# Triangular 32x32 blocks relaid by VectorE transposes instead of through DRAM, and all top-k rounds spread among the jobs of the RWKV half

## The chip, the cores and the metric

The kernel runs on 8 cores of one Trainium2 chip. Each core computes 64 of the 512 output tokens with its own copy of the inputs, and no core talks to another. The metric is the device time of the slowest core, in microseconds (us); before the change three runs gave 408.34, 426.7 and 429.79 us.

Names of the engines: PE is TensorE, ACT is ScalarE, DVE is VectorE, POOL is GpSimd, SP is SyncE (here it only issues DMAs).

## The reference, cut to what matters

One layer of a hybrid block. A normalised input of 528 tokens (16 learned ones and 512) is projected once, and the columns feed two halves that run side by side: attention over selected keys, and an RWKV-7 recurrence. Their outputs are joined, and a gated ConvFFN follows.

```python
h = layer_norm(h, ln_in_g, ln_in_b)
p = h @ w_in[l]
ya = sparse_indexed_attention(p[..., :A_COLS], ...)
yb = rwkv7_time_mix(p[..., A_COLS:], ...)
mix = jnp.concatenate([ya, yb], axis=-1) @ w_out[l]
h = layer_norm(ALPHA * h + mix, ln1_g[l], ln1_b[l])
ffn = conv_ffn(h, w_ffn_up[l], conv_w[l], conv_b[l], w_ffn_down[l])
h = layer_norm(ALPHA * h + ffn, ln2_g[l], ln2_b[l])
...
# in the attention: an index score, its top 132 keys (topk = min(256, T // 4)), softmax over those
rel = jax.nn.relu(jnp.einsum('bqhd,bsd->bqhs', qi_b, k_idx))
score = jnp.einsum('bqhs,bqh->bqs', rel, wi_b)
_, sel = lax.top_k(score, topk)
...
# in the RWKV half: one step per token
def step(S, inp):
    r_t, w_t, k_t, v_t, av_t, bv_t = inp
    sa = jnp.einsum('bhvk,bhk->bhv', S, av_t)
    S = S * w_t[:, :, None, :] + sa[..., None] * bv_t[:, :, None, :] + v_t[..., None] * k_t[:, :, None, :]
    return S, jnp.einsum('bhvk,bhk->bhv', S, r_t)
```

## The kernel before, in words

The recurrence is computed in chunks of 64 tokens: a short first chunk, and eight more, taken in pairs 1 to 4. For each chunk and head the steps inside it form a unit lower triangular system of 64 rows. It is cut into two diagonal blocks of 32 by 32 and one below them. The 128 diagonal blocks of the four pairs (4 row groups, 4 pairs, 8 heads: `NBLK`) are inverted at once, one block to a partition: tile `Ni` holds them as 1024 numbers per partition, `Xi` their inverses, and column `j` after column `j` is eliminated by a product and a sum (L1322, L1324) on DVE for the first 9 columns of a row and on POOL for the rest.

The blocks are made in another layout: `N` has the 32 rows of a block on 32 partitions, so that PE can take them as weights. Before the change SP moves them: 8 DMAs from `N` to DRAM (`blocks_in`), one from there to `Ni`; and after the inversion one from `Xi` to DRAM (`blocks_out`) and 8 back into `N`. The semaphores `inverses0` and `inverses1` tell PE that pairs 1, 2 and 3, 4 are back.

The order of the work is a list written by a small planner, `MIXERS`. Every engine walks the same list and issues its own part of each job, in order, so a step that waits holds all later ones of its engine. The jobs that matter here:

- `ix` (8): PE multiplies index queries and keys, ACT applies relu, DVE adds the weighted sum into `SC` (L1219). Two `relu` buffers, so ACT waits for DVE.
- `invb`: DVE copies `Ni` to `Xi` and sets the diagonal to 1 (L1309, L1310). `inv` (10 pieces): the elimination.
- `top` (17 rounds, 132 keys): DVE takes the 8 largest scores of each row (L1228) and marks them as taken (L1231). Rounds form a chain on DVE alone.
- for each pair `p`: `tk` transposes, `ka` makes a triangle, then `u0`, `nu`, `u` solve (PE, ACT; PE, DVE; PE, ACT), then `kx`, `qg`, `hy` and the states `zy`.
- attention per head: `S` (PE; DVE adds the bias and takes the maximum, L1339, L1341), `E` (ACT exponential), `V` (DVE), `T`, `O` (PE, ACT). `S_0` on DVE needs all 17 rounds.

`merged(a, b)` mixes two lists so that the sums of `WEIGHT` advance in proportion. Before the change 6 rounds (`EARLY_TOP`) stand ahead of the merged list, right behind the jobs `ka_2`, `bo` and `br`; the other 11 are at the head of the list that is merged with the solves. PE's results go to four PSUM slots in turn, and a job waits until the one four places ahead of it has been read out.

After `O_7` come the output projection `mix`, the norm, and the FFN, whose weights SP streams through a ring of 33 places of 512 KB in SBUF (`LATE_RAW`). The places `raw_inv` overlay `Xi`, so they are loaded after the inversion.

Of the kernel before, what the change touches and what calls it, by code (L numbers as in the profile page):

```python
# [101 lines left out]
SENT = [(1, 2), (3, 4)]  # L102

# [33 lines left out]
EARLY_TOP = 6  # L137
# [50 lines left out]
NO_SLOT = ("rd", "invb", "sq", "th", "top", "scan", "pow", "ft", "inv0", "inv", "V", "E")  # L188
# [95 lines left out]
def layer(nc, x_rows, real, far, ln_in_g, ln_in_b, w_in, q_norm_g, w_uq, kv_norm_g, w_ukv, w_iq,  # L284
# [3 lines left out]
    with ExitStack() as ctx:  # L288
# [236 lines left out]
        def _(sp):  # L525
# [72 lines left out]
            def blocks_of(dram, q, pairs):  # L598
                lo = (q * OUT_PAIR + pairs[0] - 1) * HEADS
                return dram[lo:lo + len(pairs) * HEADS].rearrange("n s t -> s n t")  # L600

            def blocks_at(q, pairs):
                cols = slice(BLK * (q % 2), BLK * (q % 2 + 1))
                return N[BLK * q:BLK * (q + 1), pairs[0]:pairs[-1] + 1, :, cols].rearrange("s p i t -> s (p i) t")
# [489 lines left out]
        def _(dve):  # L1094
# [217 lines left out]
            def invert(piece):  # L1312
# [6 lines left out]
                for j in INV_PIECES[piece]:  # L1319
# [5 lines left out]
                    if j < BLK - 2:  # L1325
                        then(last)
                    else:
                        last.then_inc(s("inverted"), 1)
# [82 lines left out]
            def inverse_norms():  # L1411
# [87 lines left out]
        def _(pe):  # L1499
# [459 lines left out]
```

## Time and profile before

| | us |
|---|---|
| three runs | 408.34, 426.7, 429.79 |
| median | 426.7 |
| span of the profiled execution, slowest core | 406.1 |
| spans of its 8 cores | 397.4 to 406.1 |
| time of the profiled execution, taken as the lowest run (the span and 2.2 around it) | 408.3 |
| PE busy | 335.4 (83%) |
| DVE busy | 210.3 (52%) |
| ACT busy | 126.5 (31%) |
| POOL busy | 80.2 (20%) |
| DMA, mean over the span | 145 GB/s |

The profile shows one execution, on its slowest core. Shares of a whole span mix stages with different limits, so the stages are read one by one. From 155 to 182 us the blocks are inverted, from 182 to 284 us solves, rounds and attention run mixed, and from 284 us on come the projection and the FFN. The median of the three runs is 18.4 us above the profiled execution.

### The profile page before, as it was taken

Reading aid. Unit: us, or ns where it says so; the run is one execution under the profiler, and the core shown is the slowest. Engines: PE = TensorE matmul, PEld = TensorE weight load, DVE = VectorE, ACT = ScalarE, POOL = GpSimd, SP = SyncE. Lnnn points to the kernel's source line nnn. Section 1 sums busy time; section 2 is a strip of 40 time slices with the busy share of each in tenths; the row PEclk is TensorE's granted clock in tenths of the full one; section 3 lists DMA queues with packets and bytes.
Section 4 is the critical chain, followed back from the end, with each engine's and each line's share of the span. In section 5 each row is a group of like instructions: output and inputs, shape, how many; then the busy total and the mean of one; then the engine's idle time right before and its main releaser. Section 6 shows DMA issues by size and latency. Waiting matters only on the chain.

```text
span 406.1 us, 7020 instructions; the slowest of 8 cores (397.4 to 406.1 us)
## 1 busy us (share of the span) xinstructions
PE 335.4 (83%) x2880; PEld 230.8 (57%) x2880; DVE 210.3 (52%) x361; ACT 126.5 (31%) x224; POOL 80.2 (20%) x134
## 2 busy tenths in 40 slices
PE   0139999989599989971697998999958999999981
PEld 0139999763299948641575787899313333445320
DVE  2889221599853595989898654321431020033105
ACT  1564445890343335441115453222100020101010
POOL 5678112014300488800000000000010000000001
PEclk9999999998989996995555998555995999999997
DMA  7952932004903104914400008500899999999000
GB/s 204 223 140 56 233 92 66 2 0 133 277 34 54 53 13 140 317 65 115 172 2 0 3 2 280 190 2 5 213 303 322 350 310 334 329 351 371 12 0 26
DMA packets 40147, 58.82 MB, mean 145 GB/s; under 512 B 13198, under 2 KB 26659, under 8 KB 40117
## 3 DMA queue, kind: packets, MB, share of 16 engines
q1 hardware_dynamic: 39605, 56.68, 46.2%
q10 hardware_dynamic: 368, 1.18, 0.9%
q0 software_dynamic: 144, 0.52, 0.4%
q8 instruction: 23, 0.38, 0.4%
q14 instruction: 7, 0.06, 0.1%
HBM read 56.92 MB, written 1.33 MB: 143 GB/s over the span
## 4 chain that ended last, share of the span: by engine, by line
PE 41%; issue 27%; DVE 17%; ACT 5%; DMA 5%; POOL 4%; POOLq 0%; SPq 0%; DVEq 0%; ACTq 0%
PE slot L1510 33%; PE slot L1589 4%; DVE SC L1231 3%; DVE m L1228 2%; DMA w_raw<-w_in 2%; DMA xin<-x_rows 2%; DVE Xi L1324 2%; PE slot L1709 2%; DVE ptmp L1322 2%; POOL h_tok L710 2%; POOL mv L699 2%; PE slot L1623 2%; DVE TOK L1352 1%; DVE kiT L1198 1%; DVE tKv L1208 1%
## 5 line engine op out<-in xcount | busy, mean ns | idle before, releaser
L699 POOL TENSOR_TENSOR mv<-mv,mhalf 128x1 f32<-128x1 f32 (+2 forms) x7 | 9.6, 1376 | 231.8 <-DVE mv L1110 231.8
L1510 PE MATMUL slot<-hT_hi,w_hi 128*128 128x264 f32 x176 | 52.7, 299 | 0.0
L1510 PE MATMUL slot<-hT_hi,w_lo 128*128 128x264 f32 x176 | 51.7, 294 | 0.0
L1510 PE MATMUL slot<-hT_lo,w_hi 128*128 128x264 f32 x176 | 51.7, 294 | 0.0
L1510 PEld LDWEIGHTS slot<-hT_hi,w_hi 128*128 128x128 f32 x176 | 35.0, 199 | 0.8 <-ACT csig L872 0.4
L1510 PEld LDWEIGHTS slot<-hT_lo,w_hi 128*128 128x128 f32 x176 | 35.0, 199 | 0.0
L1510 PEld LDWEIGHTS slot<-hT_hi,w_lo 128*128 128x128 f32 x176 | 34.9, 198 | 0.0
L1510 PE MATMUL slot<-TOK,N 32*32 32x64 f32 x352 | 21.5, 270 | 14.0 <-issue 9.8
L1543 PE MATMUL slot<-ident,h_tok 128*128 128x128 f32 (+1 forms) x32 | 7.2, 406 | 25.6 <-POOL h_tok L710 25.6
L1510 PEld LDWEIGHTS slot<-TOK,N 32*32 32x32 f32 x352 | 17.7, 141 | 15.3 <-issue 14.8
L1475 DVE TENSOR_TENSOR tap_terms<-slot,parT 128x512 f32<-128x512 f32 (+1 forms) x6 | 3.6, 641 | 37.7 <-PE slot L1905 37.7
L487 DVE TENSOR_TENSOR w_lo<-w_raw,w_hi 128x1024 fp32r<-128x1024 f32 x9 | 12.8, 1420 | 17.9 <-ACT w_hi L834 17.7
L1543 PEld LDWEIGHTS slot<-ident,h_tok 128*128 128x128 f32 (+1 forms) x32 | 5.8, 224 | 26.6 <-issue 17.6
L1028 ACT ACTIVATE TOK<-slot 32x512 f32<-32x512 f32 x15 | 8.8, 588 | 34.3 <-PE slot L1510 34.3
L1448 DVE SCALAR_TENSOR_TENSOR h_own<-h_own,slot 66x1024 f32<-66x1024 f32 x2 | 2.4, 1218 | 28.0 <-PE slot L1510 19.8
L904 ACT ACTIVATE praw<-slot,parT 128x528 f32<-128x528 f32 x9 | 6.3, 701 | 34.0 <-PE slot L1510 34.0
L1623 PE MATMUL slot<-w_raw,h_win 128*68 128x512 f32 (+1 forms) x32 | 14.2, 595 | 2.9 <-DVE Aa L1247 2.1
L834 ACT ACTIVATE w_hi<-w_raw 128x1024 fp32r<-128x1024 f32 x11 | 11.6, 1052 | 15.5 <-DMA w_raw<-w_in 15.5
L748 POOL TENSOR_TENSOR Aa<-Aa,Pp 128x576 f32<-128x576 f32 x4 | 7.3, 1814 | 28.4 <-ACT Pp L987 19.4
L1510 PE MATMUL slot<-diag,Pb 66*128 66x66 f32 (+2 forms) x80 | 12.7, 326 | 0.0
L819 ACT ACTIVATE g_rows<-slot 66x1024 f32<-66x1024 f32 (+1 forms) x3 | 2.8, 949 | 31.4 <-PE slot L1589 31.4
L1510 PE MATMUL slot<-kT,qT 64*66 64x512 f32 (+1 forms) x32 | 12.5, 520 | 0.0
(309 smaller groups left out, 768.6 us busy)
## 6 DMA issues: line engine op xcount, KB each, us to landing
w_raw<-w_in SPq DMA_DIRECT2D x11, 512.0 KB, 5.5
raw_keys<-w_ffn_up SPq DMA_DIRECT2D x9, 512.0 KB, 8.9
raw_keys<-w_ffn_up SPq DMA_DIRECT2D x9, 384.0 KB, 11.9
raw_pairs<-w_ffn_up SPq DMA_DIRECT2D x6, 512.0 KB, 10.3
raw_pairs<-w_ffn_down SPq DMA_DIRECT2D x6, 512.0 KB, 13.9
raw_parts<-w_ffn_down SPq DMA_DIRECT2D x6, 512.0 KB, 16.0
raw_parts<-w_ffn_up SPq DMA_DIRECT2D x5, 512.0 KB, 19.4
w_raw<-w_in SPq DMA_DIRECT2D x8, 256.0 KB, 3.0
```

Source lines behind the costliest of these rows:

```text
L487: eng.tensor_tensor(lo, raw_weights(u), hi, ALU.subtract).then_inc(s("low_pool" if u in POOL_UNITS else "low"), 1)
L699: pool.tensor_tensor(mv[0:r, k, 3:4], mv[0:r, k, 2:3], mhalf[0:r, :], ALU.pow).then_inc(s("rstd"), 1)
L710: pool.tensor_tensor(v, v, xin[0:ROWS[i], i, :], ALU.add).then_inc(s("normed"), 1)
L834: A(weight_parts(u)[0], raw_weights(u), ACT.Copy).then_inc(s("high"), 1)
L1028: last = A(of_all(rows, p, 1), by_head(job, rows), ACT.Copy)
L1228: then(V.max(best[:, 0, :], sc))
L1231: then(V.match_replace(sc, best[:, int(taken < 8), :], sc, TAKEN))
L1322: then(V.tensor_tensor(new, N3[:, j + 1:BLK, j:j + 1].to_broadcast([r, w, c]), X3[:, j:j + 1, 0:c].to_broadcast([r, w, c]), ALU.mult))
L1510: last = pe.matmul(dst, a, b, start=n == 0, stop=n == len(pairs) - 1)
L1543: last = pe.transpose(slot(job)[:, P * k:P * k + r], token_rows(i)[:, P * k:P * (k + 1)], ident[0:r, 0:r])
L1589: last = pe.matmul(slot(job)[0:WIN, cols], a, raw_weights(u)[:, cols], start=start, stop=stop)
L1623: last = pe.matmul(slot(job)[0:WB, cols], h_win[:, k, :], w[:, cols], start=k == 0, stop=k == KT_D - 1)
```

## The change

The blocks go from `N` to `Ni` by three DVE instructions that transpose squares of 32 by 32: one for all four row groups (right for two of them), and two more for the row groups whose block lies in the other half of the columns. The inverses go back by a fourth, in a new job `invd` at the end of the inversion stage, behind `ka_2`, `bo` and `br`. It writes over `Ni`, now also named `XD`, and PE takes its weights of `u0` and `u` from `XD`. The 18 DMAs and both DRAM tensors are gone. `EARLY_TOP` is 0: all 17 rounds are in the merged list. `raw_inv` has 2 places, not 3, so the ring has 32.

```diff
-EARLY_TOP = 6
+EARLY_TOP = 0
...
-    steps += merged(merged(first_pairs, all_of("kp") + all_of("vp", 3)), inversion)
+    steps += merged(merged(first_pairs, all_of("kp") + all_of("vp", 3)), inversion) + [("invd",)]
...
-RAW_PARTS, RAW_INV, RAW_KEYS, RAW_NORM, RAW_PAIRS, RAW_VALUES = 2 * RING, 3, 9, 2, 6, 3
+RAW_PARTS, RAW_INV, RAW_KEYS, RAW_NORM, RAW_PAIRS, RAW_VALUES = 2 * RING, 2, 9, 2, 6, 3
...
+        Ni = Ni[:, 512:]
+        XD = Ni.rearrange("p (n t) -> p n t", t=BLK)
...
-            for pairs in SENT:
-                evacuated(sp, f"ba_{pairs[-1]}")
-                for q in range(4):
-                    sp.dma_start(blocks_of(blocks_in, q, pairs), blocks_at(q, pairs)).then_inc(s("blocks_sent"), 16)
-            sp.wait_ge(s("blocks_sent"), 64 * len(SENT))
-            sp.dma_start(Ni[0:NBLK, :], blocks_in.rearrange("n s t -> n (s t)")).then_inc(s("blocks_here"), 16)
...
-            sp.wait_ge(s("inverted"), 1)
-            sp.wait_ge(s("inverted_pool"), 1)
-            sp.dma_start(blocks_out.rearrange("n s t -> n (s t)"), Xi[0:NBLK, :]).then_inc(s("inverses_out"), 16)
-            sp.wait_ge(s("inverses_out"), 16)
-            for n, pairs in enumerate(SENT):
-                for q in range(4):
-                    sp.dma_start(blocks_at(q, pairs), blocks_of(blocks_out, q, pairs)).then_inc(s(f"inverses{n}"), 16)
-
+            sp.wait_ge(s("inverses"), 1)
             load_units(RAW + RAW_PARTS, RAW_INV)
...
+            def blocks_by_row(rows, col):
+
+                src = N[rows, 1:OUT_PAIR + 1, :, col:col + BLK].rearrange("s p i t -> s t (p i)")
+                return V.transpose(Ni[rows, :].rearrange("n (s t) -> n t s", t=BLK), src)
+
             def begin_inverses():
 
-                dve.wait_ge(s("blocks_here"), 16)
+                for p in range(1, OUT_PAIR + 1):
+                    evacuated(dve, f"ba_{p}")
+                then(blocks_by_row(slice(0, P), 0))
+                blocks_by_row(slice(BLK, 2 * BLK), BLK)
+                then(blocks_by_row(slice(3 * BLK, P), BLK))
                 then(V.tensor_copy(Xi[0:NBLK, :], Ni[0:NBLK, :]))
...
+            def inverses_by_step():
+
+                dve.wait_ge(s("inverted_pool"), 1)
+                V.transpose(XD.rearrange("s n t -> s t n"), Xi.rearrange("n (s t) -> n t s", t=BLK)).then_inc(s("inverses"), 1)
...
-                pe.wait_ge(s(f"inverses{n}"), 64)
+                pe.wait_ge(s("inverses"), 1)
...
-                on_both(job, p, lambda c, i: N[second(c), p, i, BLK:CH], second, second)
+                on_both(job, p, lambda c, i: XD[second(c), HEADS * (p - 1) + i, :], second, second)
```

On DVE, before the change, the copy that starts the inversion follows the index keys (`kiT`) and stands ahead of the norm of the values and the eight index sums:

```order
L1204 TENSOR_SCALAR kiT<-kiT,parT 64x528 [waits vector_step]
L1309 COPY Xi<-Ni 128x1024 [waits blocks_here]
L1310 MEMSET Xi 128x32 [waits vector_step]
L1208 RECIPROCAL tKv<-tKv 128x528 [waits slot1_emptied]
L1219 SCALAR_TENSOR_TENSOR SC<-relu,wix,SC 66x528 [waits slot3_emptied]
```

At the same place now (lines of the changed kernel):

```order
L1182 TENSOR_SCALAR kiT<-kiT,parT 64x528 [waits vector_step]
L1287 STREAM_TRANSPOSE Ni<-N 128x32x32 [waits slot0_emptied,slot2_emptied,slot3_emptied,slot1_emptied]
L1287 STREAM_TRANSPOSE Ni<-N 32x32x32 [waits vector_step]
L1287 STREAM_TRANSPOSE Ni<-N 32x32x32
L1296 COPY Xi<-Ni 128x1024 [waits vector_step]
L1297 MEMSET Xi 128x32 [waits vector_step]
L1186 RECIPROCAL tKv<-tKv 128x528 [waits slot1_emptied]
```

Three transposes now stand ahead of the copy, and everything behind it is three instructions later. On DVE at the end of the inversion, before, from `ka_2` (KA), `bo` (BONUS) and `br` (MR) to the first round; seven rounds come ahead of the sum of `nu_1` (TOK):

```order
L1284 TENSOR_TENSOR KA<-slot,mask 128x512 [waits slot2_written,slot3_written]
L1276 TENSOR_TENSOR BONUS<-VY,slot 128x264 [waits slot0_written,shifted]
L1284 TENSOR_TENSOR MR<-slot,mask 64x8x2 [waits slot1_written]
L1284 TENSOR_TENSOR MR<-slot,mask 64x8x2
L1284 TENSOR_TENSOR MR<-slot,mask 64x512 x2
L1228 MAX m<-SC 66x8 [waits index_sum]
L1231 MATCH_REPLACE SC<-m,SC 66x528 [waits vector_step]
```

The same place now, to the sum of `nu_1`:

```order
L1262 TENSOR_TENSOR KA<-slot,mask 128x512 [waits slot2_written,slot3_written,vector_step]
L1254 TENSOR_TENSOR BONUS<-VY,slot 128x264 [waits slot0_written,shifted]
L1262 TENSOR_TENSOR MR<-slot,mask 64x8x2 [waits slot1_written]
L1262 TENSOR_TENSOR MR<-slot,mask 64x8x2
L1262 TENSOR_TENSOR MR<-slot,mask 64x512 x2
L1317 STREAM_TRANSPOSE Ni<-Xi 128x32x32 [waits inverted_pool]
L1206 MAX m<-SC 66x8 [waits index_sum]
L1209 MATCH_REPLACE SC<-m,SC 66x528 [waits vector_step]
L1341 TENSOR_TENSOR TOK<-TOK,slot 32x4x128 [waits slot3_written,vector_step]
L1341 TENSOR_TENSOR TOK<-TOK,slot 32x4x128
```

One transpose and one round stand ahead of `nu_1`, where there were seven rounds. The 17 rounds now end behind `zy_2`, where they ended ahead of `zy_1`. On PE around the first products of attention (`kT,qT` is `S`, `Z,GT` is `zy`, `TOK,N` or `TOK,Ni` of 32x64 is `u_2`), before:

```order
L1510 MATMUL slot<-Z,GT 64x64 [waits state,slot3_emptied,slot2_emptied]
L1510 MATMUL slot<-Z,GT 64x64 x7
L1510 MATMUL slot<-kT,qT 66x512 [waits slot3_emptied]
L1510 MATMUL slot<-kT,qT 66x16
L1510 MATMUL slot<-TOK,N 32x64 [waits slot0_emptied]
L1510 MATMUL slot<-TOK,N 32x64 x15
L1510 MATMUL slot<-kT,qT 66x512 [waits slot1_emptied]
L1510 MATMUL slot<-kT,qT 66x16
```

and now:

```order
L1499 MATMUL slot<-Z,GT 64x64 [waits state,slot3_emptied,slot2_emptied]
L1499 MATMUL slot<-Z,GT 64x64 x7
L1499 MATMUL slot<-TOK,Ni 32x64 [waits slot0_emptied,slot3_emptied]
L1499 MATMUL slot<-TOK,Ni 32x64 x15
L1499 MATMUL slot<-Z,GT 64x64 [waits state,slot3_emptied,slot0_emptied]
L1499 MATMUL slot<-Z,GT 64x64 x7
L1698 MATMUL slot<-ident,Aa 128x128 [waits prepped,shifted,decayed,slot1_emptied]
```

`S_0` has moved behind `u_2`, `zy_2` and the first half of `tk_3`, `S_1` and `S_2` behind `ka_3` and `kx_2`.

## Rows read from the trace of the kernel before

**Rows 1.** Spans of two cores and their mean granted TensorE clock

```profile
core 2: 397.6 us, clock 0.887
core 3: 406.1 us, clock 0.873
```

**Rows 2.** Stretches of core 3: us, busy us (instructions) by engine, granted clock, DMA

```profile
180.00:190.00 10.00, 0.25 (x6) 0.28 (x8) 9.37 (x28) 0.00 (x0) 0.00 (x0) 0.66 0.37 91
230.00:240.00 10.00, 10.00 (x187) 8.69 (x186) 6.42 (x14) 5.57 (x18) 0.00 (x0) 1.00 0.02 4
```

**Rows 3.** The same for one stretch of core 3 and of core 2

```profile
274.00:282.00 8.00, 8.00 (x93) 7.48 (x93) 0.95 (x4) 1.72 (x8) 0.00 (x0) 0.50 0.01 2
274.00:282.00 8.00, 8.00 (x32) 4.38 (x32) 3.38 (x6) 2.52 (x5) 0.00 (x0) 0.82 0.60 229
```

**Rows 4.** Timeline around the inversion's start: start, us, instruction [idle before]

```profile
144.30 0.55 DVE L1204 TENSOR_SCALAR kiT<-kiT,parT 64x528 f32<-64x528 f32 x1
144.77 0.68 DVE L1309 COPY Xi<-Ni 128x1024 f32<-128x1024 f32 x1
149.68 6.35 DVE L1219 SCALAR_TENSOR_TENSOR SC<-relu,wix,SC 66x528 f32<-66x528 f32 x8
151.12 2.66 PE L1510 MATMUL slot<-kiT,qiT 64*66 64x512 f32 x8 [1.12 <-ACT relu L819]
161.80 0.68 DVE L1284 TENSOR_TENSOR KA<-slot,mask 64x512 f32<-64x512 f32 x1 [4.01 <-PE slot L1510]
```

**Rows 5.** Groups of DVE by form: total us, mean ns, idle

```profile
L1309 DVE COPY Xi<-Ni 128x1024 f32<-128x1024 f32 x1 | 0.7, 677 | 0.0
L1324 DVE TENSOR_TENSOR Xi<-Xi,ptmp 128x30 f32<-128x30 f32 x1 | 0.2, 214 | 0.0
L1324 DVE TENSOR_TENSOR Xi<-Xi,ptmp 128x36 f32<-128x36 f32 x1 | 0.2, 198 | 0.0
```

**Rows 6.** Timeline, a DVE instruction over 1024 numbers per partition

```profile
303.07 1.27 DVE L1451 SCALAR_TENSOR_TENSOR h_own<-h_own,mv,gains 66x1024 f32<-66x1024 f32 x1
```

**Rows 7.** Timeline from the end of the inversion to `u_1`

```profile
182.66 0.33 SPq L628 DMA_DIRECT2D blocks_out<-Xi  x1
185.08 0.71 DVE L1228 MAX8 m<-SC 66x8 f32<-66x528 f32 x1
185.31 4.03 SPq L632 DMA_DIRECT2D N<-blocks_out  x8
...
189.70 0.71 DVE L1228 MAX8 m<-SC 66x8 f32<-66x528 f32 x1
189.75 1.92 PE L1510 MATMUL slot<-TOK,N 32*32 32x64 f32 x32 [9.76 <-issue]
...
193.03 1.92 PE L1510 MATMUL slot<-TOK,N 32*32 32x64 f32 x32 [1.37 <-ACT TOK L1028]
195.87 1.37 DVE L1352 TENSOR_TENSOR TOK<-TOK,slot 32x512 f32<-32x512 f32 x2
197.39 1.92 PE L1510 MATMUL slot<-TOK,N 32*32 32x64 f32 x32 [2.44 <-DVE TOK L1352]
```

**Rows 8.** Timeline: products of `S` on PE, `S_0` on DVE, `kx_2`, `mix`

```profile
209.59 2.10 PE L1510 MATMUL slot<-kT,qT 64*66 64x512 f32 x4
...
218.31 0.69 DVE L1339 SCALAR_TENSOR_TENSOR Lb<-SC,slot 66x528 f32<-66x528 f32 x1
...
225.29 1.11 PE L1510 MATMUL slot<-TOK,KA 64*64 64x64 f32 x32
...
234.17 1.15 PE L1510 MATMUL slot<-kT,qT 64*66 64x512 f32 x4
...
284.12 2.67 PE L1589 MATMUL slot<-w_raw,att_in 128*66 128x512 f32 x4
```

**Rows 9.** Timeline: the last weights, their issue and their use

```profile
360.28 1.62 SPq L558 DMA_DIRECT2D raw_inv<-w_ffn_down  x2
...
392.15 1.89 PE L1608 MATMUL slot<-raw_inv,act_own 128*64 128x512 f32 x8
```

More of the change, by code:

```diff
@@ L101 @@
 NBLK = 4 * OUT_PAIR * HEADS
-SENT = [(1, 2), (3, 4)]
 POOL_COLUMN = 9
@@ L187 @@
 MIXERS = mixers()
-NO_SLOT = ("rd", "invb", "sq", "th", "top", "scan", "pow", "ft", "inv0", "inv", "V", "E")
+NO_SLOT = ("rd", "invb", "sq", "th", "top", "scan", "pow", "ft", "inv0", "inv", "invd", "V", "E")
 FIRST_STATE = ("zy", 0)
@@ L307, in layer @@
         slots = [ctx.enter_context(nc.psum_tensor(f"slot{i}", [P, 1024], F32)) for i in range(NSLOT)]
-        blocks_in = nc.dram_tensor("blocks_in", (NBLK, BLK, BLK), F32, kind="Internal").ap()
-        blocks_out = nc.dram_tensor("blocks_out", (NBLK, BLK, BLK), F32, kind="Internal").ap()
         meta_in = nc.dram_tensor("meta_in", (HEADS, META, META), F32, kind="Internal").ap()
@@ L370, in layer @@
         key_norm = Aa[:, NJ - 1, :]
-        N, Ni, Xi, N0, X0 = lay(
-            end["wuv"], N=(len(PAIRS), HEADS, CH), Ni=(BLK * BLK,), Xi=(BLK * BLK,), N0=(META * META,), X0=(META * META,))
+        N, Xi, N0, X0, Ni = lay(
+            end["wuv"], N=(len(PAIRS), HEADS, CH), Xi=(BLK * BLK,), N0=(META * META,), X0=(META * META,), Ni=(BLK * BLK + 512,))
+        Ni = Ni[:, 512:]
+        XD = Ni.rearrange("p (n t) -> p n t", t=BLK)
         Ti, Tp = ptmp[:, 0:256], ptmp[:, 256:512]
@@ L385, in layer @@
         assert end["GT"] <= end["y_root"]
-        assert end["PT"] <= end["wuv"] and end["X0"] <= SIZE
+        assert end["PT"] <= end["wuv"] and end["Ni"] <= SIZE
         H = wad[:, 0:2 * NJ * HD].rearrange("p (n v) -> p n v", n=2 * NJ)
@@ L397, in layer @@
         raw_norm, = lay(end["SC"], raw_norm=(RAW_NORM, D))
+        assert end["raw_inv"] <= end["Ni"] - BLK * BLK
         assert end["raw_keys"] <= end["VY"] and end["raw_norm"] <= end["Dw"]
@@ L596, in _ @@
             sp.dma_start(N0[0:HEADS, :], meta_in.rearrange("i s t -> i (s t)")).then_inc(s("meta_here"), 16)
[L598 to L604, printed above, removed]
-            for pairs in SENT:
-                evacuated(sp, f"ba_{pairs[-1]}")
-                for q in range(4):
-                    sp.dma_start(blocks_of(blocks_in, q, pairs), blocks_at(q, pairs)).then_inc(s("blocks_sent"), 16)
-            sp.wait_ge(s("blocks_sent"), 64 * len(SENT))
-            sp.dma_start(Ni[0:NBLK, :], blocks_in.rearrange("n s t -> n (s t)")).then_inc(s("blocks_here"), 16)
             sp.wait_ge(s("meta_inverted"), len(META_PIECES))
@@ L1324, in invert @@
                     last = V.tensor_tensor(X3[:, j + 1:BLK, 0:c], X3[:, j + 1:BLK, 0:c], new, ALU.add)
[L1325 to L1328, printed above, removed]
+                    then(last)
+            def inverses_by_step():
+                dve.wait_ge(s("inverted_pool"), 1)
+                V.transpose(XD.rearrange("s n t -> s t n"), Xi.rearrange("n (s t) -> n t s", t=BLK)).then_inc(s("inverses"), 1)
             def logits(h):
@@ L1417, in _ @@
                     "top": select_keys, "scan": scan, "ss": inverse_norms, "ft": features, "rd": decayed_queries, "bo": bonus, "ba": from_b,
-                    "ka": from_k, "br": from_r, "invb": begin_inverses, "inv": invert, "S": logits, "V": inverse_sum, "nu": first_blocks,
+                    "ka": from_k, "br": from_r, "invb": begin_inverses, "inv": invert, "invd": inverses_by_step, "S": logits, "V": inverse_sum, "nu": first_blocks,
                     "kx": through_later, "qg": through_chunk, "zy": state}
@@ L1758, in second_blocks @@
             def second_blocks(job, p):
-                n = next(n for n, pairs in enumerate(SENT) if p in pairs)
-                pe.wait_ge(s(f"inverses{n}"), 64)
+                pe.wait_ge(s("inverses"), 1)
                 evacuated(pe, f"tk_{p}_1")
@@ L1772, in first_blocks @@
                     evacuated(pe, f"nu_{p}")
-                    on_both(job, p, lambda c, i: N[first(c), p, i, 0:BLK], first, first)
+                    on_both(job, p, lambda c, i: XD[first(c), HEADS * (p - 1) + i, :], first, first)
                 else:
```

## The prediction, made before the changed kernel ran

> **What bounds the kernel now.** The spans of the cores come first: the slowest is core 3 with 406.1 us, and core 2, with the same program, needs 397.6 us at a higher mean clock [rows 1]. So the clock that a core is granted is worth 8.5 us, which bears on a rival below. Next the busy time by stretches. From 180 to 190 us DVE works 9.37 us of 10 and PE 0.25 us: there DVE sets the pace. From 230 to 240 us PE is busy all 10 us and DVE 6.42 us: there PE does [rows 2]. The chain of waits agrees: it runs through DVE from the inversion up to the first attention logits, then through PE to the end. The timeline gives the turning point: `S_0` on DVE at 218.31 us, and from there to the projection `mix` at 284.12 us the instructions of PE follow each other nearly without a gap [rows 8].
>
> The last thing read is what hides the DMAs that the change removes. The way in costs nothing today: the copy `Xi<-Ni` follows its predecessor on DVE at once, so the blocks had long arrived [rows 4]. The way back takes from 182.66 us, when `blocks_out` is issued, to 189.75 us, when PE starts `u0_1` after an idle time of 9.76 us. But DVE does rounds in that time: the first starts at 185.08 and the fourth at 189.70, so 1.54 us each [rows 7]. Those rounds have to be done before `S_0` in any case. The round trip is hidden behind work that bounds.
>
> **The change part by part.**
>
> Three transposes in. No instruction of the trace is a transpose. Each moves 1024 numbers per partition, on 128 or on 32 partitions. The nearest rows are the copy of 1024 numbers at 677 ns [rows 5] and an operation over 1024 numbers with two tensors at 1.27 us [rows 6]. I take 1.25 us, from the second, since the copy's rate of 0.66 ns per number is not what the other operations here reach: the copy is the lower end. The Trainium skill has a rule that gives the same price, in "Vector Engine (DVE) Microarchitecture Reference", section "The reshape front-end and per-opcode configuration": the transpose keeps up one element per cycle and lane; an estimate from it is 1.07 us at the page's clock, and a fixed part.
>
> 3 x 1.25 = 3.75 us. They stand on DVE between the index keys and the copy [rows 4]. Behind them wait the norm of the values and the eight index sums, which start at 149.68; ACT's relu waits for the sums (two buffers), PE's `ix` for the relu: PE resumes at 151.12 us after waiting for ACT [rows 4]. PE's next jobs, `qp`, `tk_0`, `ka_0`, stand behind `ix` in its order, and DVE itself later waits 4.01 us for `ka_0` [rows 4]. That idle time moves along and hides nothing. So all 3.75 us pass on to the end of the inversion.
>
> The transpose out. It stands behind `ka_2`, `bo` and `br` on DVE, where the first round stood at 185.08 us [rows 7]. It starts at 185.08 + 3.75 = 188.8, ends at 190.1, and PE starts `u0_1` at 190.2 us: 0.4 us later than now. The removed way back buys nothing in time for PE, and it costs DVE 1.25 us. POOL's part of the inversion is no bound: SP waits for DVE's end last.
>
> The rounds. Seven rounds ran before DVE came to the sum of `nu_1` at 195.87 us [rows 7]; now one does. The sum needs `u0_1`, ACT's read-out, and `nu_1` on PE: from 189.75 to 193.03 + 1.92 = 194.95, so 5.2 us [rows 7]. In the new order DVE has only one round of 1.54 us for this time and waits the other 3.7 us; the sum starts at 195.5 us, 0.4 us earlier than now, with six rounds fewer done. Behind it I find no further wait of DVE: two rounds lie between `nu_1` and `u_1`, two more before `kx_1`, which PE ends 1.92 + 1.3 + 2 us or so after the sum, and the two-round pieces later cover the rest (`u0_2` and `nu_2` on PE run beside four rounds).
>
> From the sum of `nu_1` to `S_0` it is 218.31 - 195.87 = 22.4 us now, with 0.8 us of idle time. In the new order there are six more rounds, 6 x 1.54 = 9.2 us, and `zy_2` ahead of `S_0`, 0.9 us. `S_0` then starts at 195.5 + 22.4 - 0.8 + 9.2 + 0.9 = 227.2 us, 8.9 us later. The same by parts: four transposes 5.0, the wait for `nu_1` 3.7, `zy_2` 0.9, less the idle time of 0.8, is 8.8 us.
>
> What PE gives back. PE has done `u_2`, `zy_2`, both `tk_3` and `ka_3` by then. `kx_2` waits for DVE's `ka_3`, 1.4 + 0.7 us after `S_0`'s start, so 229.4 us instead of 225.29 [rows 8]: 4.1 us later. But `S_1` and `S_2` are still ahead of PE, and before they were done by then. One is 1.15 us at the full clock and 2.10 us at the half [rows 8]; PE has just been idle over 4 us, so I take one of each: 3.3 us. The rest up to `mix` is the same set of jobs, 284.12 - 225.29 = 58.8 us, and PE was full in it. Sum: 4.1 + 3.3 = **7.4 us later at `mix`**.
>
> The tail. The FFN from `mix` on is the same PE work and moves along. The ring loses one place of 32. The last weights are issued at 360.28 us and used at 392.15 us [rows 9], so a place that is free one unit later (under 2 us) has cover of over 10 us: nothing. `raw_inv` now waits for the fourth transpose, at 190 us, as now. SP loses 18 issues on a queue that mostly waits: nothing. If the tail's cover were gone, one unit costs some 1.5 us.
>
> The profiled execution gives 406.1 + 7.4 = 413.5 us of span and 415.7 us of time. The median of the three runs lies 18.4 us above the profiled execution at unchanged code; the difference belongs to either, so against the median it is 426.7 + 7.4 = **434.1 us**, 1.8% slower. The terms bound it so: transposes at 0.68 us take off 2.3 us, both `S` at full clock 0.95 us, which is +4.2; both at half clock and a clock that rises 3 us later is +10. Its own range is +4 to +10 us. That lies on both sides of 2%, which is about what a measurement of this kernel can tell from no change.
>
> **The rivals.**
>
> The transposes pay for their strides (0.15). They read with a step of 64 numbers and write with a step of 32. The rows with single numbers 32 apart: 30 numbers at 214 ns, while 36 in runs of nine take 198 ns [rows 5]. That is 0.5 ns and more per number; allowing 1.3 ns, 1024 numbers cost 0.5 to 1.4 us more, four transposes 2 to 5.5 us. The place is the same, and it decides if a transpose takes over 1.6 us. The time: +11 us, 437.7 us. For it speaks the step, against it that these rows also differ in what POOL does beside them. "SBUF — State Buffer" of the Trainium skill, in its section on the port swizzle, has a rule for this: float32 can be stepped for free up to four numbers, and each access to a new line of 16 bytes pays.
>
> PE's clock pays it back (0.15), the side of no change or faster. On core 3 the clock is 0.50 in 274 to 282 us, on core 2 it is back to 0.82 [rows 3], and core 2's span is 8.5 us shorter [rows 1]. The new order thins out attention before 227 us and packs it behind. If that keeps the clock of the slowest core up as on core 2, the result is +7.4 - 8.5 = -1.1 us, 425.6 us. A microsecond of PE work done at full instead of half clock gives back half of its time, so it decides from 15 us of work on. If 31 us were, it would be 8 us faster, 419 us. Against it: the jobs behind `nu_4` are the same set in nearly the same order, and it would have to hold on all slow cores.
>
> The start is absorbed (0.10). If PE reached `ka_0` in its old time, DVE's idle 4.01 us [rows 4] would swallow the first three transposes: +3.7 us, 430.4 us. Only the order of PE speaks against it, and it does so clearly.
>
> **How the numbers follow.** The forecast has 0.60. Slower by over 2% (8.2 us and more): the upper third of the forecast, 0.22, and nearly all of the stride rival, 0.14, and a little for a wait that I overlooked: 0.38. Faster by over 2%: a part of the clock rival, and what such a hand walk can miss: 0.07. Within 2%: 0.55. For the range the runs of the unchanged kernel count too: they lie at 408.3 and at 426.7 to 429.8 us, and the median of new ones may fall to either. The lower end is 408.3 + 2.7 = 411, the upper 429.8 + 11 = 441. It leaves out most of the clock rival at the low level and the end of the stride rival at the high one.
>
> **What would show it.** `STREAM_TRANSPOSE` at 1.25 us, four of them on core 3's DVE; the index sums starting about 3.7 us later; `u0_1` within 1 us of 189.75; DVE idle 3.7 us ahead of the sum of `nu_1`; `S_0` at 227 us; `mix` at 291.5 us; from `mix` to the end no change. Wrong would make it: transposes at 0.7 or at 2.5 us, a stretch of full clock from 250 to 280 us, or DVE waiting again behind `nu_1`.

## The result, and the profile after

| | us |
|---|---|
| four runs | 430.95, 430.95, 431.86, 431.86 |
| median | 431.4 |
| the kernel before, beside them | 408.34, 408.34, 426.7, 429.79 |
| ratio | 1.053, 95% interval 1.047 to 1.058 |
| span of the profiled execution, slowest core | 430.1 |
| spans of its 8 cores | 421.8 to 430.1 |
| mean granted clock of its cores | 0.832 to 0.842 |

The two higher times of the kernel before are left out of the ratio, as is every execution here in which the cores of a die ran slower at a lower clock. Against the rest, 409.8 us by the ratio, the change costs 21.6 us. The predicted 434.1 us is near the measured 431.4 us by luck: it was built on the median of 426.7 us, 16.9 us too high, and the predicted difference of 7.4 us is 14.2 us too small, a third of the real one. The two errors nearly cancel.

The slowest core answers to [rows 1]; all eight are slow alike, and all have a lower clock than there.

```profile
core 1: 430.1 us, clock 0.833
```

The timeline of the slowest core, DVE, answers to [rows 4, 7]: start, us, instruction [idle before].

```profile
146.26 6.43 DVE L1287 STREAM_TRANSPOSE Ni<-N 128x1024 f32<-128x1024 f32 x3
152.72 0.69 DVE L1296 COPY Xi<-Ni 128x1024 f32<-128x1024 f32 x1
...
171.91 0.68 DVE L1262 TENSOR_TENSOR KA<-slot,mask 64x512 f32<-64x512 f32 x1 [4.74 <-PE slot L1499]
...
193.77 2.00 DVE L1317 STREAM_TRANSPOSE Ni<-Xi 128x1024 f32<-128x1024 f32 x1
...
201.19 1.37 DVE L1341 TENSOR_TENSOR TOK<-TOK,slot 32x512 f32<-32x512 f32 x2 [4.05 <-PE slot L1499]
...
232.87 0.70 DVE L1328 SCALAR_TENSOR_TENSOR Lb<-SC,slot 66x528 f32<-66x528 f32 x1
```

And PE: `ix`, `u0_1`, `kx_2`, `S_1` and `mix`, to be held against [rows 4, 7, 8].

```profile
159.18 4.04 PE L1499 MATMUL slot<-kiT,qiT 64*66 64x512 f32 x8 [7.69 <-ACT relu L797]
...
195.88 1.92 PE L1499 MATMUL slot<-TOK,Ni 32*32 32x64 f32 x32 [6.45 <-issue]
...
230.99 1.40 PE L1499 MATMUL slot<-TOK,KA 64*64 64x64 f32 x32
233.62 1.15 PE L1499 MATMUL slot<-kT,qT 64*66 64x512 f32 x4 [1.24 <-DVE Lb L1328]
...
306.84 3.52 PE L1578 MATMUL slot<-w_raw,att_in 128*66 128x512 f32 x4
```

Stage by stage, profiled execution against profiled execution: this one is 1.5 us late before the first transpose; the three transposes take 6.4 us; until the transpose out a net 0.8 us more (2.2 us more up to `ka_0`, 1.4 us less in the elimination behind it); from there to `S_0` on DVE 5.9 us (the transpose out 2.0, the wait 4.05, `zy_2` 0.8, less idle time that was there before). `S_0` starts 14.6 us later than in [rows 8]. From `S_0` to `mix` it is 74.0 us where it was 65.8: 8.2 us. Behind `mix` 1.3 us. The sum is 24 us, the difference of the spans.

The 8.2 us are the piece that the prediction had with the other sign: it expected PE to give back 1.5 us of DVE's delay here. The stretches of core 1 show what happened. The columns are those of [rows 2].

```profile
230.00:240.00 10.00, 8.76 (x149) 6.37 (x150) 8.14 (x16) 5.14 (x8) 0.00 (x0) 0.67 0.01 2
240.00:250.00 10.00, 10.00 (x111) 8.08 (x108) 5.04 (x12) 2.31 (x9) 0.00 (x0) 0.50 0.01 2
250.00:260.00 10.00, 10.00 (x77) 8.31 (x73) 2.57 (x6) 3.69 (x9) 0.00 (x0) 0.50 0.01 2
```

From 240 us on PE is busy all the time, as it was at 230 to 240 us in [rows 2], but at a granted clock of 0.50 where it was 1.00 (1.2 and 2.4 GHz). In 240 to 250 us it gets through 111 matrix instructions, in the stretch of [rows 2] through 187 (not the same jobs one for one). A busy share of 100% hides this; only the clock's column tells it.

The full clock was there for a moment: on this core from 231.6 to 235.0 us, around the 1.24 us for which PE waits ahead of `S_1`. On all eight cores it comes back once more, at 257 to 262 us, lasts 6.8 us and is lost again, this time with no pause of PE over 0.1 us in that stretch.

### The profile page after: what moved, and what is told of

It reads as the page before. It is cut to its first block, busy times and chain, and to the rows that moved or that the text cites. A ratio compares the mean times of both kernels' runs of the same rounds, so it can differ in the third digit from the quotient of the medians.

```text
span 430.1 us, 7007 instructions; the slowest of 8 cores (421.8 to 430.1 us)
## 1 busy us (share of the span) xinstructions
PE 350.1 (81%) x2880; PEld 241.7 (56%) x2880; DVE 218.0 (51%) x365; ACT 126.4 (29%) x224; POOL 78.4 (18%) x134
## 4 chain that ended last, share of the span: by engine, by line
PE 45%; issue 26%; DVE 14%; DMA 6%; ACT 4%; POOL 3%; POOLq 0%; SPq 0%; DVEq 0%
PE slot L1499 37%; PE slot L1578 4%; DMA xin<-x_rows 3%; DVE SC L1209 3%; DVE m L1206 3%; DMA w_raw<-w_in 2%; PE slot L1698 2%; POOL h_tok L688 2%; DVE Ni L1287 1%; POOL mv L677 1%; PE slot L1612 1%; DVE kiT L1176 1%; DVE tKv L1186 1%; DVE TOK L1341 1%; ACT csig L850 1%
## 5 line engine op out<-in xcount | busy, mean ns | idle before, releaser
L1499 PE MATMUL slot<-hT_hi,w_hi 128*128 128x264 f32 x176 | 51.8, 294 | 0.0
L1499 PE MATMUL slot<-hT_lo,w_hi 128*128 128x264 f32 x176 | 50.8, 289 | 0.0
L1499 PE MATMUL slot<-hT_hi,w_lo 128*128 128x264 f32 x176 | 50.8, 289 | 0.0
L1499 PE MATMUL slot<-TOK,Ni 32*32 32x64 f32 x224 | 15.4, 297 | 10.7 <-issue 6.4
L1499 PEld LDWEIGHTS slot<-TOK,Ni 32*32 32x32 f32 x224 | 12.6, 159 | 11.6 <-issue 11.2
L1499 PE MATMUL slot<-kT,qT 64*66 64x512 f32 (+1 forms) x32 | 14.9, 602 | 1.2 <-DVE Lb L1328 1.2
L1499 PE MATMUL slot<-kiT,qiT 64*66 64x512 f32 (+1 forms) x32 | 9.1, 466 | 8.0 <-ACT relu L797 7.7
L1499 PE MATMUL slot<-diag,Pb 66*128 66x66 f32 (+2 forms) x80 | 15.3, 373 | 0.0
L1612 PE MATMUL slot<-w_raw,h_win 128*68 128x512 f32 (+1 forms) x32 | 12.7, 544 | 2.7 <-DVE Aa L1225 2.0
L797 ACT ACTIVATE TOK<-slot 128x1024 f32<-128x1024 f32 (+1 forms) x10 | 10.1, 1023 | 15.9 <-PE slot L1698 15.9
## 6 DMA issues: line engine op xcount, KB each, us to landing
raw_pairs<-w_ffn_down SPq DMA_DIRECT2D x5, 512.0 KB, 12.8
```

The source lines that it names most:

```text
L797: empties(A(dst, src, func, **kw), job)
L1499: last = pe.matmul(dst, a, b, start=n == 0, stop=n == len(pairs) - 1)
L1612: last = pe.matmul(slot(job)[0:WB, cols], h_win[:, k, :], w[:, cols], start=k == 0, stop=k == KT_D - 1)
```

## The experiments

My theory after the result had three parts: (a) transposes of 2.1 us on DVE's path; (b) the wait for `nu_1`, since one round covers what seven covered; (c) the clock behind `S_0`, lost to the new order. The first rival: all of it follows from the delay by the transposes. The ratios are to the kernel before on the same chip; its own medians there were 408.6 to 410.7 us. "After" in the table is the changed kernel.

| run | kernel | us | ratio (95%) |
|---|---|---|---|
| e1 | after, 6 rounds ahead | 419.3 | 1.022 (1.015 to 1.028) |
| e2 | before, no round ahead | 428.5 | 1.043 (1.034 to 1.052) |
| e3 | after, other strides | 429.5 | one run |
| e4 | e1, transposes in DVE's gaps | 412.7 | 1.009 (1.005 to 1.013) |
| e5 | after, `tk_3` unbroken | 430.7 | 1.047 (1.039 to 1.055) |
| e6 | before, `tk_3` split | 410.8 | 1.000 (0.995 to 1.004) |
| e7 | after, 12 more products | 419.0 | 1.017 (1.010 to 1.025) |
| e8 | after, 3 rounds ahead | 416.7 | 1.016 (1.007 to 1.024) |
| e9 | before, paced loads | 392.4 | 0.961 (0.955 to 0.966) |
| e10 | e4, 3 rounds ahead, paced | 395.2 to 412.6 | none |
| e11 | e4, 3 rounds ahead | 410.7 | 1.001 (0.997 to 1.006) |
| e12 | e4, paced | 397.2 | 0.972 (0.969 to 0.975) |

### e1 and e2: one half of the change at a time

```diff
-EARLY_TOP = 0      # e1, in the changed kernel
+EARLY_TOP = 6
...
-EARLY_TOP = 6      # e2, in the kernel before
+EARLY_TOP = 0
```

> The changed kernel with its six rounds ahead of the merged list again; the transposes stay. All theories: DVE no longer waits 4.05 us ahead of the sum of nu_1. My theory (the new order of the rounds costs the clock its long full stretch behind S_0): the granted clock is at 1.00 again for 20 us or more behind S_0, S_0 starts 8 to 9 us later than the 218.3 us of the kernel before, and the time is 408.3 + 8.4 (four transposes of 2.1 us) = 416.7 us, within 414 to 420. Rival (the delay of the inversion by the transposes costs the clock, whatever the order): the stretch behind S_0 stays at half clock and the time is 431.4 - 4 = 427 us or more.

> The kernel before, with its way through DRAM, and all 17 rounds in the merged list. My theory: DVE waits about 4 us for nu_1, zy_2 stands ahead of S_0 (0.9 us), and the clock loses its full stretch behind S_0 as in the changed kernel, 8 to 13 us: 408.3 + 4.9 + 10 = 423 us, within 419 to 428. Rival (the transposes' delay is the cause of the clock's loss): 408.3 + 2 to 5 = 410 to 413 us with full clock for 20 us or more behind S_0.

The relaying alone (e1) costs 2.2%, the order of the rounds alone (e2) 4.3%. In e1 the full clock behind `S_0` is there again, only later, so the delay does not take it away; in e2, with no transpose at all, it is gone. The stretches of e1 (core 3):

```profile
240.00:250.00 10.00, 10.00 (x212) 8.02 (x207) 6.34 (x14) 5.84 (x16) 0.00 (x0) 1.00 0.01 2
250.00:260.00 10.00, 9.90 (x225) 8.72 (x225) 4.37 (x9) 5.74 (x14) 0.00 (x0) 1.00 0.38 116
```

and one of e2 (core 5), with its DVE at the sum of `nu_1`:

```profile
240.00:250.00 10.00, 10.00 (x111) 8.08 (x108) 5.15 (x12) 2.26 (x9) 0.00 (x0) 0.50 0.01 2
```

```profile
200.75 1.37 DVE L1352 TENSOR_TENSOR TOK<-TOK,slot 32x512 f32<-32x512 f32 x2 [9.49 <-PE slot L1510]
```

Without rounds ahead the round trip through DRAM lies open: DVE waits 9.49 us, against 4.05 us with the transposes. That fits with the two halves (8.8 and 17.6 us by their ratios) adding up to more than the 21.6 us of the whole. Removing the way back shortens DVE's wait by 5.4 us, for a transpose of 2.0 us, but only in the order that the change itself brings. e1 is 2.6 us above its expected value; its transposes took what they should, and the interval of its ratio reaches down to 416.2 us. e2 is 0.5 us above its range of 419 to 428: my theory had 4 us for the wait. e1 also has the ring of 32 places; from `mix` to the end its slowest core needs 121.6 us, the kernel before 122.0, so the lost place shows no cost there.

### e3: what a transpose costs

```diff
-                then(blocks_by_row(slice(0, P), 0))
-                blocks_by_row(slice(BLK, 2 * BLK), BLK)
-                then(blocks_by_row(slice(3 * BLK, P), BLK))
...
+                then(V.transpose(squares(Ni[:, :]), squares(whole(slice(0, P)))))          # row, row
+                src = N[rows, 1:OUT_PAIR + 1, :, BLK:CH].rearrange("s p i t -> s t (p i)")
+                then(V.transpose(squares(Ni[rows, :]), src))                                # step 64, row
...
+                then(V.transpose(Ni[rows, :].rearrange("n (s t) -> n t s", t=BLK), squares(whole(rows))))  # row, step 32
```

> The changed kernel with another access pattern in three of its transposes (the blocks that are inverted are then other numbers, so the output is not the reference's; the amount of work is the same): the first reads and writes in a row, the second reads with a step of 64 numbers and writes in a row, the third reads in a row and writes with a step of 32, the fourth (out) is as it was, both in steps of 32. If the strides are the price: the first 1.1 to 1.3 us, the second and third between that and 2.1 us. If a transpose of 4-byte numbers costs two cycles per number whatever the step: all four 2.1 us. I hold the second for likelier, since step 64 and step 32 measured within 32 ns of each other. The time of the kernel is 431 us if all are 2.1 us.

The groups of DVE by form in e3: total us, mean ns, idle.

```profile
L1296 DVE STREAM_TRANSPOSE Ni<-N 128x1024 f32<-128x1024 f32 x1 | 1.2, 1228 | 0.0
L1298 DVE STREAM_TRANSPOSE Ni<-N 32x1024 f32<-32x1024 f32 x1 | 1.9, 1931 | 0.0
L1300 DVE STREAM_TRANSPOSE Ni<-N 32x1024 f32<-32x1024 f32 x1 | 1.9, 1924 | 0.0
L1322 DVE STREAM_TRANSPOSE Ni<-Xi 128x1024 f32<-128x1024 f32 x1 | 2.0, 2000 | 0.0
```

and in the changed kernel:

```profile
L1287 DVE STREAM_TRANSPOSE Ni<-N 32x1024 f32<-32x1024 f32 x2 | 4.2, 2116 | 0.0
L1287 DVE STREAM_TRANSPOSE Ni<-N 128x1024 f32<-128x1024 f32 x1 | 2.1, 2148 | 0.0
```

What I held for likelier was wrong. (The comments in the edit give how a transpose reads and how it writes.) In a row on both sides 1024 numbers take 1.23 us; a step on one side makes it 1.93 us, whichever side it is; on both 2.0 to 2.15 us. 32 partitions cost what 128 do: 2.12 us against 2.15 us in the changed kernel. So the price of the prediction, 1.25 us, was right for a transpose that these four are not, and its first rival, the strides, is what happened. The rule of "SBUF — State Buffer" in the Trainium skill, in its section on the port swizzle (accesses that leave a 16-byte line pay), agrees in direction; that the second stepped side adds only 0.1 to 0.2 us is seen in these rows alone.

### e4: the transposes where DVE idles

```diff
-    steps += projections("kv") + [("ba", 4), ("kmean",), ("ssq",)] + projections("v2")
+    steps += projections("kv") + [("ba", 4), ("kmean",), ("bt", 0), ("ssq",), ("bt", 1)] + projections("v2")
...
```

`bt` 0 is the large transpose in, `bt` 1 the two small ones; six rounds stand ahead, as in e1.

> The changed kernel with the six rounds ahead again and the three transposes in moved to where DVE is idle: the large one behind the centring of the index keys (idle 2.34 us there), the two small ones behind the norm of the queries (idle 3.47 us). Expected: two of the three disappear, the first two of them nearly wholly; 2.15 - 2.3 and 4.2 - 3.5 leave 0 to 0.9 us on the path, so the inversion ends 5.5 to 6.5 us earlier than in e1 and the time is 408.3 + 2.0 (transpose out) + 0.5 = 411 us, within 408 to 414, if the clock is as before. If the delay of the inversion is what costs the clock, e4 has the clock pattern of before even if e1 has not.

```profile
126.59 2.25 DVE L1287 STREAM_TRANSPOSE Ni<-N 128x1024 f32<-128x1024 f32 x1
129.08 0.57 DVE L1165 RECIPROCAL tQ<-tQ 128x66 f32<-128x66 f32 x1 [0.24 <-ACT tQ L797]
130.20 4.36 DVE L1287 STREAM_TRANSPOSE Ni<-N 32x1024 f32<-32x1024 f32 x2
```

Of DVE's idle 2.34 us ahead of the reciprocal 0.24 us is left, so the large one costs next to nothing. e4 is 6.5 us faster than e1: the same three transposes, 6.6 us here, in a different place. Part (a) holds. Part (b) is not tested here, since six rounds stand ahead; e7 prices it.

### e5 and e6: is it the order of the transposes on PE?

In the kernel before the full clock follows on the 16 PE transposes of `tk_3` in one piece; in the changed kernel `S_0` stands in their middle.

```diff
+MIXERS.remove(("S", 0))        # e5, in the changed kernel
+MIXERS.insert(MIXERS.index(("tk", 3, 1)) + 1, ("S", 0))
...
+MIXERS.remove(("S", 2))        # e6, in the kernel before
+MIXERS.insert(MIXERS.index(("tk", 3, 0)) + 1, ("S", 2))
```

> The changed kernel with one job moved: S_0 stands behind tk_3_1, where it stood between tk_3_0 and tk_3_1. S_0 is then 1.7 us later on PE and still 2 us ahead of DVE's 17th round. Theory A (the full clock behind S_0 comes from the 16 transposes of tk_3 in one piece, with S behind them): the granted clock stays at 1.00 for over 20 us from about 235 us on, and the time falls by 6 to 9 us, to 423 to 425 us. Theory B (the stretch is lost because PE has less work queued and idles around S_0, whatever the order of tk_3): the clock as in the changed kernel (3.4 us full, then half) and 431 us, within 1.5 us.

> The kernel before with one job moved: S_2 stands between tk_3_0 and tk_3_1, where it stood behind both. Theory A (the unbroken 16 transposes raise the clock): the long full stretch at 223 to 250 us is lost or starts over 5 us later, and the time is 5 to 9 us above the 408.3 us. Theory B: no change, within 1.5 us.

Both refute theory A: nothing changes either way (430.7 us where theory A had 423 to 425, and 410.8 us where it had 5 to 9 us more than before). But e5 shows where to look. Its core 2: `u0_3` on PE, and stretches of 4 us.

```profile
234.94 1.62 PE L1501 MATMUL slot<-TOK,Ni 32*32 32x64 f32 x32 [2.29 <-DVE Lb L1330]
```

```profile
228.00:232.00 4.00, 4.00 (x76) 2.86 (x75) 3.79 (x10) 2.91 (x3) 0.00 (x0) 0.94 0.02 4
232.00:236.00 4.00, 1.71 (x30) 1.31 (x30) 3.83 (x8) 0.35 (x1) 0.00 (x0) 0.91 0.00 0
236.00:240.00 4.00, 4.00 (x56) 2.44 (x52) 3.35 (x8) 2.49 (x6) 0.00 (x0) 0.50 0.00 0
```

The clock does rise. Then PE overtakes DVE and stands 2.29 us for the read-out of `S_0`; the clock falls, and does not come back although PE is busy all of the next 20 us. The changed kernel has the same with 1.24 us. So far this is a coincidence in time.

### e7 and e8: filling that gap

```diff
             def through_later(job, p):        # e7, in the changed kernel
+                if p == 2:
+                    for _ in range(12):
+                        pe.transpose(slot(job)[:, 0:P], Aa[:, 0, 0:P], ident[:, :])
                 evacuated(pe, f"u_{p}")
...
-EARLY_TOP = 0                                 # e8, in the changed kernel
+EARLY_TOP = 3
```

> The changed kernel with 12 needless 128 by 128 transposes on PE ahead of kx_2, at about 231 us; their results are written over. They cost 12 x 0.21 = 2.5 us at half clock on PE, 1.24 us of which PE idles there anyway. If PE's clock is what the changed kernel lost and more dense work at this point brings it back: the long full stretch returns and the time falls by 4 to 8 us in spite of the added work, to 423 to 427 us. If the clock does not depend on that: 432 to 434 us.

> The changed kernel with three rounds ahead of the merged list (EARLY_TOP = 3), between its own 0 and the 6 of the kernel before. Three rounds are 4.6 us and cover the 4.05 us that DVE waits for nu_1. Expected: DVE's idle time ahead of the sum of nu_1 under 0.6 us, S_0 at 228.5 to 229.5 us after the same start. If the lost cover is what costs the clock, the time is that of e1, 419 us within 2; if the order behind S_0 is (tk_3 is split by S_1 here too), the long full stretch stays away and it is 427 us.

The added products of e7 (core 3), its `S_1` and `mix`, then its stretches and DVE at the sum of `nu_1`:

```profile
231.38 1.74 PE L1771 MATMUL slot<-ident,Aa 128*128 128x128 f32 x12
234.13 1.15 PE L1499 MATMUL slot<-kT,qT 64*66 64x512 f32 x4
...
293.83 3.32 PE L1578 MATMUL slot<-w_raw,att_in 128*66 128x512 f32 x4
```

```profile
232.00:236.00 4.00, 4.00 (x75) 3.15 (x75) 3.90 (x7) 1.57 (x3) 0.00 (x0) 1.00 0.02 4
236.00:240.00 4.00, 4.00 (x90) 3.07 (x84) 3.86 (x10) 2.00 (x4) 0.00 (x0) 1.00 0.01 4
```

```profile
201.42 1.38 DVE L1341 TENSOR_TENSOR TOK<-TOK,slot 32x512 f32<-32x512 f32 x2 [4.05 <-PE slot L1499]
```

1.7 us of needless work makes the kernel 12.4 us faster: `S_1` no longer waits, the clock stays at 1.00, and from `S_0` (233.10 us on DVE) to `mix` it takes 60.7 us and not 74.0. This is the direct test of part (c). The clock had risen at 231.9 us, as in the changed kernel at 231.6 us, so the added products do not bring it up; with them it is not lost. Whether the filled pause or the kind of product did that, e7 alone does not tell.

e7 also prices part (b). DVE still waits 4.05 us for `nu_1` and does `zy_2` ahead of `S_0`, yet the kernel is as fast as e1, which has neither (419.0 and 419.3 us). PE gives that delay back, as more of its jobs are done by then: 60.7 us from `S_0` to `mix` where the kernel before needs 65.8. As far as e1 and e7 show, the delay costs time only through the clock.

e8 closes the same gap without added work: three rounds ahead cover the wait for `nu_1`, DVE's `S_0` comes at 227.80 us, PE of the slowest core has no wait from 225 us to 250 us, and the time is 416.7 us. `S_1` splits `tk_3` in it, as `S_0` does in the changed kernel, so the second expectation of e8 is refuted and the first, 419 us within 2, is missed by 0.3 us on the good side.

But a pause of PE in full clock does not always end it. On core 4 of e8 the clock rises at 224.7 us, PE then waits 0.58 and 0.88 us, and the clock stays up to 262 us:

```profile
224.00:228.00 4.00, 3.25 (x45) 1.99 (x44) 3.83 (x8) 1.19 (x3) 0.00 (x0) 0.91 0.00 0
228.00:232.00 4.00, 3.29 (x74) 2.51 (x78) 3.45 (x8) 2.28 (x4) 0.00 (x0) 1.00 0.02 4
```

Core 4 of e2 has one wait of 0.85 us, also just behind the rise of the clock, and there the clock falls at 227 us. So the length of the pause does not decide it alone; what else does is open.

### e9: the other fall of the clock

The kernel before loses its clock too, at 251 us ([rows 3] show the half clock that follows), and e6 had one core without that: core 4, 386.5 us. First two stretches of e6's core 3 and what its PE shows there, then the same stretches of its core 4:

```profile
248.00:252.00 4.00, 3.53 (x87) 2.65 (x86) 2.29 (x5) 1.55 (x5) 0.00 (x0) 0.97 0.99 326
252.00:256.00 4.00, 2.51 (x38) 2.39 (x38) 1.56 (x4) 0.60 (x1) 0.00 (x0) 0.50 0.98 298
```

```profile
253.49 1.13 PE L1512 MATMUL slot<-TOK 64*64 64x64 f32 x30 [1.86 <-issue]
```

```profile
248.00:252.00 4.00, 4.00 (x90) 3.78 (x86) 2.47 (x6) 2.20 (x7) 0.00 (x0) 1.00 1.03 382
252.00:256.00 4.00, 4.00 (x65) 3.25 (x66) 2.48 (x6) 1.79 (x6) 0.00 (x0) 1.00 0.51 163
```

On core 3 PE stands while the DMA engines are full (share 0.99) with nine loads of 512 KB. The burst can go with a loss of the clock even without a pause. On cores 0, 1 and 2 of e6 PE pauses for 0.1 us at most, and the clock falls; core 1:

```profile
248.00:252.00 4.00, 4.00 (x87) 3.80 (x86) 0.73 (x2) 1.83 (x6) 0.00 (x0) 0.56 1.01 334
```

```diff
-            load_units(EARLY_RAW, RAW_KEYS)
+            for n in range(RAW_KEYS):
+                if n:
+                    product(sp, ORDER[JOBS[f"ka_{OUT_PAIR}"] + 3 * n])
+                load_units(EARLY_RAW + n, 1)
```

> The kernel before with its nine raw_keys loads (4.5 MB, issued in one piece at 240 to 244 us) issued one by one, each behind three more jobs of PE. In the profiles PE stands still for 1 to 2 us in the middle of that burst, waiting for nothing that the profile shows, and the clock is at half for 24 to 37 us behind it; one core that had no such gap (the kernel before with tk_3 split, core 4) spans 386.5 us where its neighbours span 400 to 409. If the burst makes that gap and the gap costs the clock: the full clock lasts to over 270 us on most cores, and the time falls by 10 to 20 us. If the clock falls there for another reason (its own limit on a full stretch): within 2 us of the kernel before.

392.4 us, 3.9% faster than the kernel before. Its core 5, SP and two stretches; then the landing of these loads (issues, KB, median us) before, and in e9:

```profile
243.95 24.44 SPq L558 DMA_DIRECT2D raw_keys<-w_ffn_up  x9
```

```profile
250.00:260.00 10.00, 10.00 (x199) 8.32 (x195) 6.48 (x15) 4.00 (x13) 0.00 (x0) 1.00 0.63 175
260.00:270.00 10.00, 10.00 (x223) 9.32 (x221) 3.94 (x12) 3.80 (x16) 0.00 (x0) 1.00 0.61 156
```

```profile
raw_keys<-w_ffn_up SPq DMA_DIRECT2D x9, 512.0 KB, 8.9
```

```profile
raw_keys<-w_ffn_up SPq DMA_DIRECT2D x9, 512.0 KB, 4.3
```

In the kernel before all eight cores have a pause of PE "for nothing that the profile shows" in this burst (0.62 to 2.70 us), in e9 none has one between 238 and 285 us. All eight keep the full clock for over 60 us, where they had it for 27 to 34 us. So issuing these loads in one burst is what costs the clock here, on most cores; that it does so by the pause is not shown, as the cores of e6 tell. What PE pauses for is most likely its own code: the page lists a queue for it on the same DMA engines,

```profile
q8 instruction: 23, 0.38, 0.4%
```

and on all eight cores of the kernel before one of these packets, of 16 KB, ends 1.2 to 1.5 us before PE goes on, always ahead of one of the same two instructions of PE. That is a coincidence in eight cases, not an experiment. "Runtime: NRT & Kernel Launch" of the Trainium skill, section "Instruction fetch mechanics", has the sequencer fetch its next block by a DMA queue of its own, mostly hidden; under a DMA share of 0.99 it seems not to have been.

### e10 to e12: the best of both

The edits of e4 and e9 together, with three (e10) or six rounds ahead (e12); e11 is e10 without that of e9.

```diff
-EARLY_TOP = 6      # e10 and e11, in e4
+EARLY_TOP = 3
```

> The changed kernel with its transposes in moved into DVE's idle gaps, three rounds ahead, and the paced loads: the candidate that is to beat both kernels. Without the pacing I expect e8 less 4 to 6 us of transposes; with it, if the burst costs the clock, 390 to 400 us; if it does not, 409 to 412 us.

> The same without the pacing of the loads: transposes in the gaps and three rounds ahead. e4 with six rounds ahead took 412.7 us, and three rounds were 2.5 us better than six where the transposes stood on the path (416.7 against 419.3). So 410 us, within 408 to 412, about the time of the kernel before.

> e4 (transposes in DVE's gaps, six rounds ahead) with the paced loads of e9. In e4 the transposes cost 2 to 3 us against the kernel before, mainly the one out (2.0 us on DVE ahead of the first round). If the costs add: 392.4 + 2.5 = 395 us, within 393 to 397, so the way through DRAM stays the better one even when everything else is repaired. If the relaid blocks save something elsewhere once the clock is steady: 391 us or less.

e11 is as fast as the kernel before, within 0.6%, as expected. e10 has no ratio, since its four runs spread from 395.2 to 412.6 us: in three of them one or two of the eight cores take 402.6 to 410.9 us at a clock of 0.87 or less. Its expectation is neither met nor refuted. In the profiled one core 4 lost the clock at 246.6 us with no pause of PE in the timeline and the loads paced (DMA share 0.59), so neither a pause nor a full burst is needed. e12 is 2.8% faster than the kernel before, just above its expected 393 to 397 us, but 1.2% slower than e9, where only the loads are paced. The relaying by transposes costs 3 to 5 us even in the better places (e4 over the kernel before, e12 over e9). The best kernel of the study is e9, without any part of the change.

## Why the prediction was wrong in size

- **Three transposes in, 1.25 us each, all on the path.** On the path they were, as laid out; PE waited 7.69 us for the first relu, and the idle time ahead of `ka_0` (4.74 us now) swallowed nothing. The size was 2.1 us each: 6.4 us for 3.75.
- **The transpose out.** 2.0 us for 1.25. `u0_1` at 195.88 us is 6.1 us later than before, predicted 0.4; of the 5.7 us between, 1.5 are this execution's late start, 3.4 the price of the four transposes and 0.8 more time behind PE.
- **The wait for `nu_1`.** 4.05 us for 3.7: right in place and size. That it costs the kernel nearly its whole length was wrong: without the loss of the clock (e7) it costs nothing that can be seen.
- **`S_0` at 227.2 us.** It was 232.87: 1.5 from the late start, 3.4 from the price of the transposes, the rest small.
- **What PE gives back.** `kx_2` was said to wait for DVE's `ka_3`. It does not, it takes `ka_2`; it ran at 230.99 us, ahead of DVE's `S_0`. PE waited behind it, 1.24 us for the read-out of `S_0`, and with that wait filled (e7) or covered (e8) the clock is kept.
- **"The rest up to `mix` is the same set of jobs, 58.8 us, and PE was full in it."** This is the step that failed. The jobs are the same, their pace is not: at half clock they take longer, and e7 puts a price on it, 12.4 us. The prediction had the clock as a rival, but only as one that gives back; that the new order could take a stretch of full clock away was not on the list, although the clock's column of [rows 2] stood beside the 10.00 of PE.
- **The tail.** 1.3 us, predicted nothing. The lost ring place does not explain it, as e1 has the same ring and no such loss; what it is was not tried.
- **The chances.** "Within 2%" had 0.55 and "slower by over 2%" 0.38; it came out 5.3% slower. The range of 411 to 441 us holds the measured time because it spans both levels at which the kernel before had been timed, not because the sum of the terms was right.
- **The rivals.** The strides (0.15) are what happened to the transposes: 3.4 us more for the four, inside the 2 to 5.5 us that the rival gave them. The absorbed start (0.10) did not happen. The clock (0.15) decided, on the other side.

The relaying costs 8.8 us (e1), or 3.6 if moved (e4); the order of the rounds costs the rest of the 21.6 us, 12.8, and e7 gets 12.4 of it back with the clock alone. Shown is that the new order loses the clock (e1, e2) and that filling or covering PE's wait keeps it (e7, e8). Not settled is what makes the clock fall: waits of 0.9 us on e8 did not, and the changed kernel at 264 to 269 us, three cores of e6 and core 4 of e10 lost it with no wait. Nor is it settled why it then stays at half for 20 us and more of full PE.

## What to carry to other kernels

A busy share of 100% on PE says nothing about its pace: multiply it by the granted clock, and look for waits of PE inside a stretch of full clock, since filling one of 1.24 us was worth 12 us here; but such a wait is a place to try, not a rule, as shorter ones did no harm in e8. Before taking work away from ahead of a wait, count what it covered. And where PE pauses for no reason in the profile, look at the DMA share: spreading a burst of loads that nobody needs yet was worth more here than anything done to the instructions.

## What the runs showed of the hardware

- A transpose on DVE of 1024 f32 per partition (steps of 32 or 64 numbers): 1.23 us in a row, 1.93 us with one stepped side, 2.0 to 2.15 us with two; 2.12 us on 32 partitions and 2.15 us on 128.
- After 2.29 us of waiting (e5), or 1.24 us (after), PE's clock went from 1.00 to 0.50 and stayed there through the next 20 us of unbroken small matrix products, 111 of them in 10 us. With 12 products of 128x128 in the gap (e7) it stayed at 1.00 to 259 us. Waits of 0.58 and 0.88 us (e8, core 4) left it at 1.00, and on the eight cores of the changed kernel it fell at 264 to 269 us with no wait over 0.1 us.
- A burst of nine 512 KB loads at a DMA share of 0.99 went with a pause of PE of 0.6 to 2.7 us on all eight cores of the kernel before, and with half clock; at a share of 0.6 (e9) there was neither for over 60 us, and the kernel was 17 us faster. With the burst, three cores of e6 lost the clock without a pause and one kept it.
